# Norm1's sums of squares from the feature-major x on GpSimd, and the token-major x loaded later, in four blocks

### What is the reference?

```python
def rms_norm(x, g):
    y = x * lax.rsqrt(jnp.mean(x * x, axis=-1, keepdims=True) + 1e-6)
    return y * g

xn = rms_norm(h, norm1_g)
cb, cc, cu, q, k, v, g_conv, g_attn = jnp.split(xn @ w_in, ...)    # w_in 1024 x 8192
y_conv = short_conv(cb, cc * cu, conv_w) @ w_out_conv
y_attn = diff_attention(rotary(q), rotary(k), v, ...) @ w_out_attn
h = h + (sigmoid(g_conv) * y_conv + sigmoid(g_attn) * y_attn) @ w_o
# PEER: 8 heads pick 16 experts each out of 16384, per token, every expert a row u and a row v
h = h + peer_ffn(rms_norm(h, norm2_g), w_q, keys1, keys2, u_tab, v_tab)
out = rms_norm(h, final_norm_g)
```

### What does the change do?

GpSimd squares each feature-major chunk as it lands and adds the eight up; four matmuls with a column of ones turn the sum into the tokens' sums, ahead of the last two feature chunks of key tile 2. The squares lie where the token-major x goes, so its loads wait for the adds; they are issued, a block of 512 KB each, ahead of the weight chunks c3, b0, b2 and b3. The copies of the own rows and the split of the normed rows move behind, and the rests of the feature-major x wait for the squares. Norm1's gain is a load of its own. In the final norm, each of the two sets of tokens gets its own sum, root and factors; set 0 is finished between two groups of experts, VectorE scales both, and SyncE stores both. The sum goes to two banks, one for each reader.

```diff
+X_TURNS = [("c", 3), ("b", 0), ("b", 2), ("b", 3)]
+SUM_BANKS = (7, 5)
...
@@ SyncE
             for name, part in ISSUED[1:]:
+                if (name, part) in X_TURNS:
+                    b = X_TURNS.index((name, part))
+                    sp.wait_ge(squares_added, DC - 1)
+                    sp.dma_start(x_sb[:, b], x_tok[b]).then_inc(x_in[b], 16)
...
                 if (name, part) == ("k", 1):
-                    for b in range(TB):
-                        sp.dma_start(x_sb[:, b], x_tok[b]).then_inc(x_in[b], 16)
                     sp.dma_start(const_sb[:], consts).then_inc(const_in, 16)
...
+            sp.wait_ge(out_first_ready, 1)
+            sp.dma_start(out[:, 0], o_sb[:, 0]).then_inc(stored, 16)
@@ GpSimd
             for c in range(DC):
                 pool.wait_ge(xT_in[[c in feats for feats in X_PARTS].index(True)], 16)
                 pool.tensor_copy(xT_own[:, c], xT_raw[:, c, 0:EXT]).then_inc(own_turned, 1)
+                pool.tensor_tensor(x_sq[:, c], xT_raw[:, c], xT_raw[:, c], ALU.mult).then_inc(squared, 1)
+            for c in range(1, DC):
+                pool.wait_ge(squared, c + 1)
+                if c > 1:
+                    pool.wait_ge(squares_added, c - 1)
+                pool.tensor_tensor(x_sq[:, 0], x_sq[:, 0], x_sq[:, c], ALU.add).then_inc(squares_added, 1)
...     (the eight copies x_sb -> h_sb move from here to behind the rope copies and the mask)
@@ ScalarE
+            act.dma_start(x_g[:, 0:DC], norm1).then_inc(g1_in, 16)
...
-            for b in range(TB):
-                squares(b)
-            act.wait_ge(n1_sq, TB)
-            act.activation(std[:], stat[:], ACT.Sqrt, scale=1.0 / D, bias=eps[:, 0:1]).then_inc(n1_std, 1)
+            act.wait_ge(n1_mm, 1)
+            act.activation(std[:], bank[:, 7, 0:TB], ACT.Sqrt, scale=1.0 / D, bias=eps[:, 0:1]).then_inc(n1_std, 1)
...     (x_hi from behind rotate(3) to behind rotate(7), after k_mm == KT)
+            def last_root(k):
+                act.wait_ge(f_sum, k + 1)
+                act.activation(std[:, k:k + 1], bank[:, SUM_BANKS[0], k:k + 1], ACT.Sqrt, scale=1.0 / D, bias=eps[:, 0:1])\
+                    .then_inc(f_std, 1)
...
                 if g == SET_DONE:
                     last_squares(0)
+                    last_root(0)
             act.activation(warm[:, 1:2], eps[:], ACT.Sqrt)
             last_squares(1)
-            act.activation(std[:, 0:2], bank[:, 7, 0:2], ACT.Sqrt, scale=1.0 / D, bias=eps[:, 0:1]).then_inc(f_std, 1)
-            copy(o_sb[:, 0], o_gain[:, 0], scale=rs_f[:, 0:1]).then_inc(out_first_ready, 1)
-            act.dma_start(out[:, 0], o_sb[:, 0]).then_inc(stored, 16)
+            last_root(1)
@@ VectorE
                     dve.wait_ge(own_turned, c + 1)
+                    dve.wait_ge(squared, c + 1)
                     v.scalar_tensor_tensor(xT_lo[:, c], xT_raw[:, c], g1[:, c:c + 1], xT_hi[:, c].bitcast(F32),
                                            ALU.mult, ALU.subtract).then_inc(xT_lo_done, 1)
...     (x_lo from behind rotate(3) to behind rotate(7))
+            def finish(k):
+                dve.wait_ge(f_sq, k + 1)
+                own.after(v.tensor_tensor(o_gain[:, k], bank[:, Y_BANKS[k], 0:QW], rows_sb[:, 1], ALU.mult))
+                dve.wait_ge(f_sum, k + 1)
+                own.after(v.tensor_scalar(ms_eps[:, 0:1], bank[:, SUM_BANKS[1], k:k + 1], -0.5 / D, -0.5 * EPS, ALU.mult, ALU.add))
+                dve.wait_ge(f_std, k + 1)
+                own.after(v.reciprocal(rs_0[:, 0:1], std[:, k:k + 1]))
+                own.after(v.scalar_tensor_tensor(rs_t[:, 0:1], rs_0[:, 0:1], ms_eps[:, 0:1], rs_0[:, 0:1], ALU.mult, ALU.mult))
+                own.after(v.scalar_tensor_tensor(rs_f[:, k:k + 1], rs_t[:, 0:1], 1.5, rs_0[:, 0:1], ALU.add, ALU.mult))
+                v.tensor_scalar(o_sb[:, k], o_gain[:, k], rs_f[:, k:k + 1], None, ALU.mult)\
+                    .then_inc(out_ready if k else out_first_ready, 1)
...
+                if g == SET_DONE + 1:
+                    finish(0)
             weigh(len(GROUPS) - 1)
+            finish(1)
@@ TensorE
+            def token_sums():
+                pe.wait_ge(tables_made, ONES_SET)
+                pe.wait_ge(squares_added, DC - 1)
+                for b in range(TB):
+                    last = pe.matmul(bank[:, 7, b:b + 1], x_sq[:, 0, b * P:(b + 1) * P], made_sb[:, columns(MADE, "ones")][:, 0:1],
+                                     start=True, stop=True)
+                last.then_inc(n1_mm, 1)
...
-            keys(2)
+            keys(2, token_sums)
             keys(3, row_factors)
...
+            def set_squares(k):
+                pe.wait_ge(f_sq, k + 1)
+                for b in SUM_BANKS:
+                    last = pe.matmul(bank[:, b, k:k + 1], pair, stat[:, k:k + 1], start=True, stop=True)
+                last.then_inc(f_sum, 1)
```

More of the change, by code:

```diff
@@ L140, in after, with decoder_block @@
         self.eng.wait_ge(self.sem, self.k)
-def decoder_block(nc, x_tok, x_first, x_rest, k_first, weights, consts, params, last_gain, rope_k, experts, out):
+def decoder_block(nc, x_tok, x_first, x_rest, norm1, k_first, k_next, weights, consts, params, last_gain, rope_k, experts, out):
     ctx = ExitStack()
@@ L187, in decoder_block @@
         s_x.close()
+        s_sq = ExitStack()
+        x_sq = space(s_sq)("x_sq", [P, DC, T])
+        s_sq.close()
         x_lo = a("x_lo", [P, TB, D], F32R)
@@ L302, in decoder_block @@
         x_in = [sem(f"x_landed{b}") for b in range(TB)]
+        g1_in = sem("g1_landed")
         k0_in = [sem(f"k0_landed{k}") for k in range(K_PARTS)]
         k1_in = sem("k1_first_tile_landed")
+        squared, squares_added, n1_mm = sem("x_squared"), sem("squares_added"), sem("n1_sums")
         own_turned, rope_spread, xT_in = sem("own_turned"), sem("rope_spread"), [sem(f"xT_landed{k}") for k in range(len(X_PARTS))]
@@ L310, in decoder_block @@
         idle_set = sem("idle_in_set")
-        eps_set, n1_sq, n1_std, n1_rs = sem("eps_set"), sem("n1_squares"), sem("n1_std"), sem("n1_rsqrt")
+        eps_set, n1_std, n1_rs = sem("eps_set"), sem("n1_std"), sem("n1_rsqrt")
         k0_hi_done, k0_lo_done = sem("k0_hi_done"), sem("k0_lo_done")
@@ L346, in decoder_block @@
             sem("f_squares"), sem("f_sum"), sem("f_std"), sem("out_ready"), sem("stored"))
-        rs_f_ready, out_first_ready = sem("rs_f_ready"), sem("out_first_ready")
+        out_first_ready = sem("out_first_ready")
         block = ctx.enter_context(nc.Block())
@@ L450, in load @@
                     sp.wait_ge(*released(*RINGED[RINGED.index((name, part)) - RING]))
-                sp.dma_start(chunk_in(name, part), weights[LOADS.index((name, part)) - 1]).then_inc(chunk_sem(name, part), 16)
-            sp.dma_start(x_g[:, 0:DC + T], x_first[:, 0:DC + T]).then_inc(xT_in[0], 16)
+                sp.dma_start(chunk_in(name, part), weights[LOADS.index((name, part)) - 2]).then_inc(chunk_sem(name, part), 16)
             for k, feats in enumerate(X_PARTS):
-                if k == 0:
-                    continue
-                src = x_first[:, DC + T:].unsqueeze(1) if k < 2 else x_rest[k - 2]
+                src = x_first[k].unsqueeze(1) if k < 2 else x_rest[k - 2]
                 sp.dma_start(xT_raw[:, feats.start:feats.stop], src).then_inc(xT_in[k], 16)
             for name, part in ISSUED[1:]:
+                if (name, part) in X_TURNS:
+                    b = X_TURNS.index((name, part))
+                    sp.wait_ge(squares_added, DC - 1)
+                    sp.dma_start(x_sb[:, b], x_tok[b]).then_inc(x_in[b], 16)
                 if (name, part) == ("k", 1):
-                    sp.dma_start(k_raw(2), weights[0][:, 0:K_TILE]).then_inc(k1_in, 16)
-                    sp.dma_start(k_raw(3), weights[0][:, K_TILE:CHUNK]).then_inc(chunk_sem("k", 1), 16)
+                    sp.dma_start(k_raw(2), k_next[0]).then_inc(k1_in, 16)
+                    sp.dma_start(k_raw(3), k_next[1]).then_inc(chunk_sem("k", 1), 16)
                 else:
@@ L507, in _ @@
                 pool.tensor_copy(xT_own[:, c], xT_raw[:, c, 0:EXT]).then_inc(own_turned, 1)
-            pool.wait_ge(own_turned, DC)
[L509 to L516, removed]
+                pool.tensor_tensor(x_sq[:, c], xT_raw[:, c], xT_raw[:, c], ALU.mult).then_inc(squared, 1)
[4 more added lines that the diff above has]
+                pool.tensor_tensor(x_sq[:, 0], x_sq[:, 0], x_sq[:, c], ALU.add).then_inc(squares_added, 1)
+            pool.wait_ge(own_turned, DC)
+            pool.wait_ge(squares_added, DC - 1)
             pool.wait_ge(rope_in, 16)
@@ L529, in _ @@
                 .then_inc(mask_made, 1)
+            pool.wait_ge(x_in[0], 16)
+            for n in range(SETS * QUARTERS):
+                k, g = n // QUARTERS, n % QUARTERS
+                if n:
+                    pool.wait_ge(own_copied, n)
+                pool.tensor_copy(h_sb[at_quarter(g), k], x_sb[k * TQ:(k + 1) * TQ, 0, g * QW:(g + 1) * QW])\
+                    .then_inc(own_copied, 1)
```

(58 more changed lines are left out.)

### What does the profiler show before the change?

One profiled execution on the slowest core, in us unless ns is written; L12 is line 12 of the kernel. 1 busy time (PEld: TensorE's weight loads), 2 busy tenths in 40 slices (PEclk: granted clock), 3 DMA queues, 4 the chain that ended last, 5 costly groups with the idle time before them and its releaser, 6 DMA issues.

```text
span 390.5 us, 4854 instructions; the slowest of 8 cores (386.4 to 390.5 us)
## 1 busy us (share of the span) xinstructions
PE 254.1 (65%) x1884; PEld 129.8 (33%) x1884; DVE 197.5 (51%) x501; ACT 98.9 (25%) x190; POOL 91.5 (23%) x99
## 2 busy tenths in 40 slices
PE   7999999999989999885868331333631133312433
PEld 3777253663325776441424110111210011100101
DVE  1638864424472001529343499999744344444453
ACT  3676952420347213111021401111000000000003
POOL 3148000000000000004540345454852443220000
PEclk9999999999999999997898867555655665566655
DMA  7999998999999999999999999999999999999991
GB/s 197 303 330 342 345 345 259 319 344 345 336 345 343 350 347 342 332 336 337 294 347 345 343 340 342 341 336 351 308 339 326 349 345 342 344 341 343 320 317 74
DMA packets 19519, 126.75 MB, mean 325 GB/s; under 512 B 2308, under 2 KB 2692, under 8 KB 5160
## 3 DMA queue, kind: packets, MB, share of 16 engines
q0 software_dynamic: 9504, 67.11, 50.4%
q1 hardware_dynamic: 9272, 58.15, 44.2%
q10 hardware_dynamic: 720, 1.18, 1.1%
HBM read 126.17 MB, written 0.26 MB: 324 GB/s over the span
## 4 chain that ended last, share of the span: by engine, by line
PE 38%; DMA 30%; DVE 17%; issue 7%; ACT 5%; POOL 1%; SPq 1%; POOLq 1%; DVEq 0%; ACTq 0%
DMA uv_first<-in_experts,expert 11%; DMA uv_first<-in_experts,last_rows 10%; PE bank L1151 9%; PE bank L1367 8%; DVE junk_d L1088 7%; DMA home<-in_weights 5%; PE bank L1172 5%; PE bank L1173 4%; PE bank L1174 4%; DMA ring<-in_weights 4%; PE bank L1167 2%; PE bank L1342 2%; DVE ms L869 1%; ACT sga L671 1%; ACT prob L650 1%
## 5 line engine op out<-in xcount | busy, mean ns | idle before, releaser
L484 POOL DMA_INDIRECT ring<-in_experts,expert x22 | 24.2, 1102 | 164.7 <-DVE expert L1044 138.9
L1367 PE MATMUL bank<-ring,spread 128*32 128x256 f32 x176 | 19.7, 600 | 38.5 <-DVE spread L1099 38.5
L1151 PE MATMUL bank<-ring,xT_own 128*64 128x512 f32 x192 | 43.4, 597 | 0.0
L1367 PE MATMUL bank<-uv,spread 128*32 128x256 f32 x176 | 20.4, 606 | 31.9 <-DVE spread L1099 31.9
L740 ACT ACTIVATE hid<-dots,rs 128x4 f32<-128x4 f32 (+2 forms) x20 | 5.9, 296 | 136.6 <-DVE dots L1088 125.6
L1088 DVE CUSTOM_DVE_ANT_0 junk_d<-ring,xd 128x1024 bf16<-128x1024 f32 x22 | 26.9, 1224 | 20.2 <-DMA ring<-in_experts,expert 19.1
L1088 DVE CUSTOM_DVE_ANT_0 junk_d<-uv,xd 128x1024 bf16<-128x1024 f32 x22 | 27.0, 1225 | 19.0 <-DMA uv<-in_experts,expert 17.3
L484 POOL DMA_INDIRECT uv<-in_experts,expert x22 | 24.6, 1118 | 25.6 <-PE bank L1367 18.7
L1367 PE MATMUL bank<-home,spread 128*32 128x256 f32 x96 | 11.0, 616 | 28.9 <-DVE spread L1099 28.9
L1367 PEld LDWEIGHTS bank<-ring,spread 128*32 128x32 f32 x176 | 7.3, 162 | 49.4 <-DVE spread L1099 42.3
L1088 DVE CUSTOM_DVE_ANT_0 junk_d<-home,xd 128x1024 bf16<-128x1024 f32 x12 | 14.7, 1225 | 14.9 <-DMA home<-in_experts,expert 14.6
(11 more groups left out here) (241 smaller groups left out, 503.5 us busy)
## 6 DMA issues: line engine op xcount, KB each, us to landing
ring<-in_weights SPq DMA_DIRECT2D x40, 1024.0 KB, 15.2
late<-in_weights SPq DMA_DIRECT2D x4, 1024.0 KB, 28.2
home<-in_weights SPq DMA_DIRECT2D x4, 1024.0 KB, 21.0
x_sb<-in_x_tok SPq DMA_DIRECT2D x4, 512.0 KB, 17.5
uv<-in_weights SPq DMA_DIRECT2D x2, 1024.0 KB, 19.5
x_g<-in_x_rest SPq DMA_DIRECT2D x3, 512.0 KB, 11.6
ring<-in_k_first ACTq DMA_DIRECT2D x4, 256.0 KB, 8.7
ring<-in_weights SPq DMA_DIRECT2D x2, 512.0 KB, 15.4
```

The lines of the kernel that those rows point to most:

```text
L484: pool.indirect_dma_start(out=dst, out_offset=None, in_=table, in_offset=bass.IndirectOffsetOnAxis(ap=rows, axis=0)).then_inc(landed, 16)
L1151: last = pe.matmul(bank[half * OWN:(half + 1) * OWN, b], lhs(2 * part + c), w[:, c, half], start=fresh and part == 0 and c == 0, stop=part ...
L1367: last = pe.matmul(bank[at_quarter(g), b, 0:QW], lhs, w[:, g * QW:(g + 1) * QW], start=start, stop=stop)
```

### What were the times without the change?

| what | value |
| --- | --- |
| median of 3 runs (lowest to highest) | 394.05 us (393.37 to 398.1) |
| the profiled execution: its time, its span | 392.69 us, 390.5 us |
| spans of the eight cores | 386.4 to 390.5 us |
| TensorE matmul, VectorE busy | 254.1 us (65%), 197.5 us (51%) |
| ScalarE, GpSimd busy | 98.9 us (25%), 91.5 us (23%) |
| DMA | 126.75 MB, mean 325 GB/s |
| the chain that ended last, by engine | TensorE 38%, DMA 30%, VectorE 17% |

### What happened to the run time?

Run time went up by 3.2%.

| what | before | after |
| --- | --- | --- |
| median | 394.03 us | 407.73 us |
| ratio of after to before, 95% interval | | 1.032 [1.028, 1.036] |
| the profiled execution: time, span | 392.69, 390.5 us | 405.8, 404.0 us |
| spans of the eight cores | 386.4 to 390.5 us | 395.5 to 404.0 us |
| DMA | 126.75 MB, mean 325 GB/s | 126.75 MB, mean 314 GB/s |

The change made the kernel 3.2% slower, some 12.6 us. The forecast was 397.3 us, 392.3 to 401.0.

What follows compares the result with a forecast made beforehand. TensorE was taken to bound the kernel up to 73 us, full DMA engines from there to the gathers' end. 394.05 + 3.6 + 0.8 - 0.5 is 398; likeliest 397.3 us as GpSimd may be quicker, range 392.3 to 401.0.

Steps and rivals of the forecast that it cites:

- TensorE's delay by that sum at the seventh feature chunk of key tile 2: TensorE asks for GpSimd's sum at 25.03 us and gets it at 28.7 us: a stall of 3.6 us.
- What bounds the first 73 us: Up to 73 us TensorE bounds the kernel, while the DMA engines run dry for want of free ring slots.
- The sum's arrival at 28.7 us: On GpSimd from 10.96 us: six squares with copies take 8.8 us, seven dependent adds 8.9, ending at 28.7 us.
- VectorE's rests wait too, some tenths: VectorE's rests of the feature-major x also wait for GpSimd's squares, costing some tenths of a microsecond.
- Less in flight, 0 to 1.5 us for the four late loads of the token-major x: At 60 us up to half a MB less can be in flight, 0 to 1.5 us at 340 GB/s.
- Half a microsecond back at the end: The kernel's tail, where set 0 is finished early, gives back about 0.5 us.
- A delay passes through one to one: A delay of the first 73 us reaches the end, as the DMA engines are full from there through the gathers.

### Why was the prediction wrong?

It forecast the right side by the right mechanism, and sized it at a quarter: 3.3 us were forecast and 12.6 came, outside the range. The main cause of the loss is GpSimd's chain of eight squares and seven adds: with it taken out, the kernel was 3.3 us slower than the one before instead of 12.6. The term that failed is TensorE's delay by that sum at the seventh feature chunk of key tile 2, forecast at 3.6 us and measured at 9.0 on the slowest core.

- **What bounds the first 73 us: right.** TensorE is busy all the time from 38 to 73 us, releases the ring slots, and a delay of it isn't caught up, since the DMA engines are full afterwards. The c projection, the first work behind key tiles 2 to 4, began 9.9 us later in the mean of eight cores (48.0 for 38.0 us) and the kernel ended 12.6 us later. The DMA engines of the slowest core, at a share of 1.00 from 46 to 55.5 us before, were at 0.02.

- **The sum's arrival at 28.7 us: the step that failed.** It was worked out from two short GpSimd sums, as if GpSimd worked alone. The adds ended at 33.04 us on the slowest core, 4.4 us later: the six squares with their copies took 11.4 us for 8.8 and the adds 11.7 for 8.9, from a start 0.9 us earlier. The small matmuls that turn this sum into the tokens' sums, another 1.0 us on TensorE, were priced at nothing. So the seventh chunk began at 34.07 us for 25.03. A product of 128 x 512 takes GpSimd 1.04 us by itself and 1.5 beside VectorE, a small copy 0.24 and 0.70, an add 1.29 and 2.08; the means were 1.33, 0.48 and 1.55, against 1.27, 0.2 and 1.27 in the forecast. The estimate of an operation by itself was good. Left out was that both engines slow down where VectorE reads two tensors from SBUF while GpSimd reads from it too. The Trainium skill says so in "SBUF — State Buffer", section "Who interferes with whom": a VectorE instruction with two SBUF inputs contends with a GpSimd instruction that reads SBUF. This trace agrees: VectorE's split of a key tile, 1.23 us before, took 2.29 beside the adds, and 1.21 with the adds taken out.

- **"VectorE's rests wait too, some tenths": 4.5 us.** Key tile 2 began at 24.8 instead of 20.3 us in the mean, for the last rest waits for the last squares (21.4 us) and a slowed split follows. This delay and the stop for the sum lie side by side, so the stop itself shows as only 1.71 us idle, and GpSimd, which had no pause over 0.2 us from 10.3 to 33.0 us, sets the whole 9 of the slowest core. With the adds alone taken out the kernel was 5.1 us above the one before instead of 12.6; with squares and adds out, 3.3. By these differences GpSimd's sums are 9.3 us of the loss, give or take 2, and the adds 7.5 of them, give or take 3.

- **Nothing was forecast for the clock.** After the stop for the sum, on four of the eight cores the granted clock was down to 0.50 to 0.67 from 34 to 36 us, and they took 16.0 to 17.6 us from those small matmuls to the c projection, the other four 14.5. That is why the mean delay is 9.9 us and not 9.0. The same happened at 24 to 28 us on five cores (0.53 to 0.69), behind the wait for key tile 2, but there GpSimd's chain hides it.

- **Nothing was forecast for the start.** TensorE's first key product comes 1.9 us later in the mean (8.5 for 6.6 us). Norm1's gain as a load of its own ahead of the first keys is the likely reason; no run put it back alone. In the kernel without the sums and with the token-major x loaded at its old place, the granted clock then fell on six of eight cores toward 1.2 GHz for some microseconds; that kernel was still 3 us slower than the one before, and the two cores whose clock didn't fall began the c projection at 38.0 and 38.3 us, the others at 39.8 to 41.4. In the changed kernel this hides behind GpSimd's chain, at least in part.

- **Less in flight, 0 to 1.5 us for the four late loads of the token-major x: not contradicted.** With x loaded early and the sums kept, the ratio was 1.0246 [1.0178, 1.0314] against 1.032 [1.028, 1.036], and with no sums both places of x gave about 3 us. The times leave anything from nothing to 3 us. The traces say that it isn't nothing: without the sums the DMA share from 40 to 50 us was 0.80 in the mean with the late loads and 1.00 with x at its old place.

- **Half a microsecond back at the end: none.** From the last expert's product to the issue of the last store it was 4.18 us (384.00 to 388.18) and is 4.11 (397.80 to 401.91). VectorE's chain is shorter by a step, but the sum needs four passes of TensorE, 1.01 us for 0.59.

- **A delay passes through one to one: nearly.** From 9.9 us at the c projection it grew to 12.2 at the first queries, in the mean of the cores. On the slowest core TensorE, waiting longer for their weights, did the last 40 products of the first queries in 3.76 us for 2.41; its chain of waits shows the two pieces:

```profile
161.05 22.09 DMA home<-in_weights
183.19 3.76 PE bank L1399 x40
```

and that of the slowest core before:

```profile
151.38 19.22 DMA home<-in_weights
170.64 2.41 PE bank L1367 x40
```

The granted clock in the stretch from 183 to 187 us is 0.63, and 1.00 in the same place of the kernel before; the stretch between, from the load's issue to its landing, is 2.9 us longer, presumably because the queue ahead of it is further behind.

The sum, redone by rows: 394.0, plus 9.9 for TensorE's delay and 2.3 that it grew by up to the first queries, plus 0.6 from there to the first gather, is 406.8, against 406.6 by the ratio.

### What carries over to other kernels?

Before work is moved to an idle GpSimd, its operations are priced as one unbroken chain, with every VectorE operation beside it slowed, and the chain's end is set against the moment at which the bounding engine asks for it; here a chain of some 23 us had 15. What comes free is worth nothing if it wasn't on the path: with ScalarE's four squares and the 2 MB ahead of key chunk 2 away, and GpSimd's sums too, key tile 2 began at 20.4 us, and at 20.3 in the kernel before. A pause of a busy TensorE is priced with the clock that may fall behind it. And a small load put ahead of the first large one is priced by when the first product can start; here that is the likely reason for some 3 us.

### What did the runs show of the hardware?

- GpSimd and VectorE, both on f32 tensors with two inputs in SBUF, slow each other: VectorE's 128 x 512 operation goes from 0.7 to 1.5 us and its 128 x 1024 one from 1.23 to 2.29, GpSimd's 128 x 512 product from 1.04 to 1.5 and its add from 1.29 to 2.08.
- The Trainium skill, "GPSIMD Engine Reference", section "Elementwise — side-by-side cycle accounting", has 4497 ns for a sum over 2048 f32 elements. A quarter of it, an estimate by that page, is 1.12 us for 512; the adds here took 1.26 to 1.29 where they ran at their fastest.
- After 2.2 to 2.3 us of idle TensorE ahead of the first products, one core kept a granted clock of 1.00 and another fell to 0.58 in the next 3 us, in the same execution of the same program. After the wait for the sum, 0.5 to 3.3 us, four of eight cores kept 1.00 and four fell to 0.50 in one of the next stretches of 2 us.
- In the kernel before with the squares and adds added, nobody waiting for them, and GpSimd's copies of own rows moved behind the mask, GpSimd issued its first gather 9.2 us after the first queries in the mean of eight cores, 4.5 in the kernel before, with nothing in the profile to wait for. The changed kernel, with the same chain and order, took 5.1. Not explained.
